# Heads of a decoder's projection passes and attention: split first loads, reordered loads and transposes

### What is the reference?

```python
mod = cond @ ada_w[l] + ada_b[l]
sh1, sc1, g1, sh2, sc2, g2 = split(mod, 6)
h = x * (1 + sc1) + sh1
# layer 0
proj = h @ w_in                         # q, k | v, output gate | gates
# end of layer 0
y = ybuf[dest] * weight                 # two experts per token, summed
x = layer_norm(ALPHA * x + (1 + g2) * y, ln_g, ln_b)
kv = x @ b_w_kv
k_sh, v_sh = rope(kv[:, :, 0], positions), kv[:, :, 1]
# layer 1, three branches
q = rope(h @ w_q, positions)
o = softmax(q k^T in a band) v
```

### Which lines change?

The first 512 tokens of the query-key pass are loaded in four pieces of two row groups each, and copied, subtracted and awaited piece by piece. In "vo" the first load of modulation weights is issued behind the first row store, amid the weight pieces, and the next pass's weights are loaded in step 1 of the loop instead of ahead of it. In the key pass the rest of the first weight pieces waits for the first gathered sum; the rotation table is loaded later and awaited by the first rotation; ScalarE and VectorE split weights of banks 1 and 2 after the split of tile 0; and TensorE transposes tile 1 behind all three banks of tile 0. In the attention the first four blocks of q, k and v are loaded ahead of the rest.

```diff
@@ project_qk
+                            pe.wait_ge(first_lo, k // WK + 1)
...
+                def first_rows_hi(g):
+                    act.wait_ge(first_in[g], 16)
+                    rows = slice(g * WK, (g + 1) * WK)
+                    nc.scalar.activation(hT[:, 0, 0, rows, :], full[:, rows, :], ACT.Copy).then_inc(first_hi, 1)
...
-                load(0)
+                for g in range(NP):
+                    act.dma_start(full[:, g * WK:(g + 1) * WK, :], d["hT"][g * WK:(g + 1) * WK, :, 0:MACRO].rearrange("k p t -> p k t")).then_inc(first_in[g], 16)
                 for g in range(NP):
                     fw.wait(act, g, 4)
                     rows = slice(g * WK, (g + 1) * WK)
                     nc.scalar.activation(ws[:, 0, rows, 0:QK], fw.w[:, g, :, :], ACT.Copy).then_inc(whi_ready, 1)
-                rows_hi(0, 0)
+                    if g:
+                        first_rows_hi(g - 1)
+                first_rows_hi(NP - 1)
...
-                weights_lo(slice(0, QK), 0)
-                rows_lo(0, 0)
+                for g in range(NP):
+                    rows = slice(g * WK, (g + 1) * WK)
+                    dve.wait_ge(whi_ready, g + 1)
+                    nc.vector.tensor_tensor(ws[:, 1, rows, 0:QK], fw.w[:, g, :, :], ws[:, 0, rows, 0:QK], ALU.subtract).then_inc(wlo_ready, 1)
+                    dve.wait_ge(first_hi, g + 1)
+                    nc.vector.tensor_tensor(hT[:, 0, 1, rows, :], full[:, rows, :], hT[:, 0, 0, rows, :], ALU.subtract).then_inc(first_lo, 1)
@@ project
-        FIRST = {"vo": KD // WK, "k": KD // WK * NBK, "v": 2, "q": 2}[which]
+        FIRST = {"vo": KD // WK, "k": KD // WK, "v": 2, "q": 2}[which]
...
-                def weights():
+                def weights(since, until):
                     for n, (rows, cut) in enumerate(pieces):
-                        if n >= NPF:
+                        if n >= NPF and since <= n < until:
...
                         if first_layer and n == 2 * NPF:
                             store_rows(0, 0)
-                    if following:
+                            lm.sync_stages(sp)[0][0](0, 0)
+
+                def next_weights(c, j):
+                    if following and isinstance(c, int) and c == 1:
                         sp.wait_ge(wlo_ready, len(pieces))
                         fw.load(sp, following[0](), following[1])
...
                 if fused:
+                    sp.wait_ge(cb.ysum_ready, 1)
+                    weights(0, 2 * NPF)
                     cb_load(1, 1)
-                    weights()
+                    rotations()
+                    weights(2 * NPF, len(pieces))
...
-                skewed(pe, [(lambda c, j: bank(c, j, 0), 0)] + ([] if turned_in else [(transposes, 1)]) + [(lambda c, j: bank(c, j, 1), 0)]
-                       + ([(roped_transposes, -1)] if roped_out else []) + [(lambda c, j: bank(c, j, 2), 0)]
+                skewed(pe, [(lambda c, j: bank(c, j, 0), 0)] + ([] if turned_in else [(other_tiles(transposes) if fused else transposes, 1)]) + [(lambda c, j: bank(c, j, 1), 0)]
+                       + ([(roped_transposes, -1)] if roped_out else []) + [(lambda c, j: bank(c, j, 2), 0)] + ([(second_tile(transposes), 1)] if fused else [])
...
-                stages = combining[:1] + [(first_tile(split), 2), (later_tiles(split), 1)] if fused else [(split, 1), (rest_of_weights, 1)]
+                stages = combining[:1] + [(first_tile(split), 2), (rest_of_weights, 2), (later_tiles(split), 1)] if fused else [(split, 1), (rest_of_weights, 1)]
@@ attention
+        HEAD = 4
...
+                sp.dma_start(q[:, 0, 0:HEAD * P], d["qT"][0][:, 0:HEAD * P]).then_inc(first_in, 16)
+                sp.dma_start(k[:, 0, 0:HEAD * P], d["kT"][0][:, 0:HEAD * P]).then_inc(first_in, 16)
...
+                sp.dma_start(v[:, 0, 0:HEAD, :], by_block(d["v"][:, 0:OW], 0)[0][:, 0:HEAD, :]).then_inc(first_in, 16)
...
-                    if x.jj == 0:
+                    if x.n == 0:
+                        pe.wait_ge(first_in, 48)
+                    elif x.jj == (0 if x.hpi else HEAD // 2):
                         pe.wait_ge(in_sem[x.par], 16 * loads(x.hpi))
```

More of the change, by code:

```diff
@@ L342, in project_qk @@
         h_in, hi_ready, lo_ready = ph.sem("h_in"), ph.sem("hi_ready"), ph.sem("lo_ready")
+        first_hi, first_lo, first_in = ph.sem("first_hi"), ph.sem("first_lo"), [ph.sem(f"first_in{g}") for g in range(NP)]
         w_dram = d["a_w_in"][0].rearrange("(p k) n -> p k n", k=KD)
@@ L392, in step @@
                 def step(m, j):
-                    pe.wait_ge(hi_ready, m + 1)
-                    pe.wait_ge(lo_ready, m + 1)
+                    wait_from(pe, hi_ready, m)
+                    wait_from(pe, lo_ready, m)
                     for h in range(2 * AH):
@@ L407, in _ @@
             def _(act):
+                def first_rows_hi(g):
+                    act.wait_ge(first_in[g], 16)
+                    rows = slice(g * WK, (g + 1) * WK)
+                    nc.scalar.activation(hT[:, 0, 0, rows, :], full[:, rows, :], ACT.Copy).then_inc(first_hi, 1)
                 def rows_hi(m, j):
-                    act.wait_ge(h_in, 16 * m + 16)
+                    act.wait_ge(h_in, 16 * m)
                     wait_from(act, g_done, m - 1)
@@ L430, in step @@
                     if not (isinstance(m, int) and m == NM - 1):
-                        act.wait_ge(lo_ready, m + 1)
+                        if isinstance(m, int) and m == 0:
+                            act.wait_ge(first_lo, NP)
+                        else:
+                            act.wait_ge(lo_ready, m)
                         settle(act, waited)
@@ L450, in weights_lo @@
                         rows = slice(g * WK, (g + 1) * WK)
-                        raw = wst[:, rows, :] if before else fw.w[:, g, :, :]
-                        nc.vector.tensor_tensor(ws[:, 1, rows, cut], raw, ws[:, 0, rows, cut], ALU.subtract).then_inc(wlo_ready, 1)
+                        nc.vector.tensor_tensor(ws[:, 1, rows, cut], wst[:, rows, :], ws[:, 0, rows, cut], ALU.subtract).then_inc(wlo_ready, 1)
                 def rows_lo(m, j):
-                    dve.wait_ge(hi_ready, m + 1)
+                    dve.wait_ge(hi_ready, m)
                     nc.vector.tensor_tensor(hT[:, j, 1, :, :], full[:, :, :], hT[:, j, 0, :, :], ALU.subtract).then_inc(lo_ready, 1)
-                weights_lo(slice(0, QK), 0)
-                rows_lo(0, 0)
+                for g in range(NP):
[4 more added lines that the diff above has]
+                    nc.vector.tensor_tensor(hT[:, 0, 1, rows, :], full[:, rows, :], hT[:, 0, 0, rows, :], ALU.subtract).then_inc(first_lo, 1)
                 weights_lo(slice(QK, WC), NP)
@@ L2115, in project @@
         w_rows = w_dram.rearrange("(p k) n -> p k n", k=KD)
-        NC_IN = 1 + roped_out + 2 * modulated
-        FIRST = {"vo": KD // WK, "k": KD // WK * NBK, "v": 2, "q": 2}[which]
+        NC_IN = 1 + 2 * modulated
+        cs_in = ph.sem("cs_in")
+        FIRST = {"vo": KD // WK, "k": KD // WK, "v": 2, "q": 2}[which]
         pieces = [(slice(k, k + WK), slice(g * CH, (g + 1) * CH)) for g in range(NBK) for k in range(0, KD, WK)]
@@ L2149, in consts, with rotations @@
                         lm.sync_start(sp)
+                def rotations():
                     if roped_out:
-                        sp.dma_start(cs[:, :, :, :].rearrange("p a c e -> p (a c e)"), d["cs"]).then_inc(c_in, 16)
+                        sp.dma_start(cs[:, :, :, :].rearrange("p a c e -> p (a c e)"), d["cs"]).then_inc(cs_in, 16)
                 if fused:
@@ L2202, in _ @@
                     load(1, 1)
-                    weights()
+                    rotations()
+                    weights(0, len(pieces))
                     stages = [(lambda c, j: None if isinstance(c, int) and c < 2 else load(c, j), 3)]
                 if lm:
-                    stages += lm.sync_stages(sp)[:1]
+                    lm_load, lm_lead = lm.sync_stages(sp)[0]
+                    stages += [(later_tiles(lm_load) if first_layer else lm_load, lm_lead)]
                 if first_layer:
                     stages += [(lambda c, j: None if isinstance(c, int) and c == 0 else store_rows(c, j), 1)]
-                skewed(sp, stages + ([(store_rows, 1)] if fused else []) + [(store_roped, -1) if roped_out else (store, 0)] + (lm.sync_stages(sp)[1:] if lm else []))
+                skewed(sp, stages + ([(store_rows, 1)] if fused else []) + [(store_roped, -1) if roped_out else (store, 0)] + (lm.sync_stages(sp)[1:] if lm else []) + [(next_weights, 0)])
                 if fused:
@@ L2252, in roped_transposes, with second_tile, other_tiles @@
                         ins.then_inc(rt_ready, 1)
-                skewed(pe, [(lambda c, j: bank(c, j, 0), 0)] + ([] if turned_in else [(transposes, 1)]) + [(lambda c, j: bank(c, j, 1), 0)]
-                       + ([(roped_transposes, -1)] if roped_out else []) + [(lambda c, j: bank(c, j, 2), 0)]
+                def second_tile(stage):
```

(24 more changed lines are left out.)

### What does the profiler show before the change?

One profiled execution on the slowest core, in us unless ns is written; L12 is line 12 of the kernel. 1 busy time (PEld: TensorE's weight loads), 2 busy tenths in 40 slices (PEclk: granted clock), 3 DMA queues, 4 the chain that ended last, 5 costly groups with the idle time before them and its releaser, 6 DMA issues. The chain is left out here.

```text
span 4341.7 us, 53941 instructions
## 1 busy us (share of the span) xinstructions
PE 3820.0 (88%) x17338; PEld 2823.4 (65%) x17338; DVE 2163.3 (50%) x4777; ACT 1434.4 (33%) x3066; POOL 500.1 (12%) x457
## 2 busy tenths in 40 slices
PE   6999797979779999967998989979996959999990
PEld 3888675868645555546886767868785735555550
DVE  4222313865445555546754333225436845555557
ACT  2222213622233333331212113226574433333334
POOL 0010000000001111114530003321000001111103
PEclk8999897989879999988998999989997969999995
DMA  7343314633179999975547533234355349999988
GB/s 253 126 135 116 127 69 140 197 132 103 56 270 391 389 391 389 390 288 186 180 125 229 170 128 92 72 108 144 119 168 169 129 172 388 392 388 391 388 319 324
DMA packets 651696, 949.09 MB, mean 219 GB/s; under 512 B 31977, under 2 KB 522361, under 8 KB 630309
## 3 DMA queue, kind: packets, MB, share of 16 engines
q1 hardware_dynamic: 596570, 770.89, 51.6%
q0 software_dynamic: 27360, 99.63, 5.9%
q10 hardware_dynamic: 27632, 76.87, 4.5%
HBM read 745.37 MB, written 201.93 MB: 218 GB/s over the span
## 5 line engine op out<-in xcount | busy, mean ns | idle before, releaser
L1533 PE MATMUL ex_gu<-ex_wgu,ex_hT 128*128 128x512 f32 x2016 | 910.7, 595 | 6.9 <-ACT ex_hT L1588 6.9
L1533 PEld LDWEIGHTS ex_gu<-ex_wgu,ex_hT 128*128 128x128 f32 x2016 | 374.8, 191 | 383.8 <-issue 369.5
L1665 DVE TENSOR_TENSOR ex_wds<-ex_wd,ex_wds 128x2048 fp32r<-128x2048 f32 x126 | 288.9, 2293 | 248.2 <-ACT ex_wds L1595 248.2
L1551 PE MATMUL ex_acc<-ex_wds,ex_aT 128*128 128x512 f32 x1512 | 385.7, 404 | 7.7 <-DVE ex_aT L1661 7.7
L2242 PE MATMUL pvo_mm<-pvo_ws,pvo_hT 128*128 128x512 f32 x1536 | 362.0, 395 | 8.7 <-POOL pvo_hT L2393 8.7
L2242 PEld LDWEIGHTS pvo_mm<-pvo_ws,pvo_hT 128*128 128x128 f32 x1536 | 289.1, 190 | 72.9 <-POOL pvo_hT L2393 9.6
L1610 ACT ACTIVATE ex_sg<-ex_gu 128x256 f32<-128x256 f32 x126 | 48.5, 385 | 828.5 <-PE ex_gu L1533 828.5
L1551 PEld LDWEIGHTS ex_acc<-ex_wds,ex_aT 128*128 128x128 f32 x1512 | 278.3, 191 | 65.5 <-DVE ex_aT L1661 8.1
L982 PE MATMUL am_acc<-am_ws,am_yT 128*128 128x512 f32 x1152 | 293.2, 410 | 20.8 <-issue 15.0
L2242 PE MATMUL pq_mm<-pq_ws,pq_hT 128*128 128x512 f32 x1152 | 270.1, 395 | 21.4 <-POOL pq_hT L2393 21.4
L2242 PE MATMUL pv_mm<-pv_ws,pv_hT 128*128 128x512 f32 x1152 | 270.1, 395 | 15.7 <-DVE pv_hT L2366 13.0
(11 more groups left out here) (355 smaller groups left out, 5373.7 us busy)
## 6 DMA issues: line engine op xcount, KB each, us to landing
ex_wgu<-in_moe_w_gate_dram SPq DMA_DIRECT2D x126, 1024.0 KB, 8.9
ex_wgu<-in_moe_w_up_dram SPq DMA_DIRECT2D x126, 1024.0 KB, 12.2
ex_wd<-in_moe_w_down_dram SPq DMA_DIRECT2D x126, 1024.0 KB, 6.4
ybuf_scratch<-ex_y ACTq DMA_DIRECT2D x126, 512.0 KB, 6.5
pv_m_w<-in_ada_w_dram SPq DMA_DIRECT2D x16, 1536.0 KB, 7.8
pvo_r_w<-in_ada_w_dram SPq DMA_DIRECT2D x32, 512.0 KB
vo_scratch<-pvo_vo SPq DMA_DIRECT2D x16, 1024.0 KB, 3.9
x_scratch<-am_x SPq DMA_DIRECT2D x32, 512.0 KB, 2.9
```

The source lines that it names most:

```text
L1533: ins = nc.tensor.matmul(gu[j][:, :, :], hT[:, j, k, :], wgu[:, jw, k, :, :], start=(k == 0), stop=(k == KD - 1))
L1551: ins = nc.tensor.matmul(acc[half][:, :], aT[:, hi_a, k, :], wds[:, j, hi_w, k, half * CH:(half + 1) * CH], start=(k == 0 and n == 0), sto ...
L1665: nc.vector.tensor_tensor(wds[:, j, 1, :, :], wd[:, j, :, :], wds[:, j, 0, :, :], ALU.subtract).then_inc(wlo_ready, 1)
```

### What were the times without the change?

| | us |
|---|---|
| median of 3 runs | 4338.2 |
| lowest, highest | 4337.43, 4338.21 |
| profiled execution's own time | 4343.49 |
| its span | 4341.7 |
| TensorE matmul busy | 3820.0 (88%) |
| VectorE busy | 2163.3 (50%) |
| ScalarE busy | 1434.4 (33%) |
| GpSimd busy | 500.1 (12%) |

### What did the forecast say?

The kernel was taken as mostly limited by TensorE, idle where the change acts. Four heads, 7 + 10 + 4.5 + 4 = 25.5 us, taken as 24, gave 4314 us, range 4306 to 4325.

### Faster or slower?

About level: a run takes 0.49% less time than it did.

| | before | after |
|---|---|---|
| median of 6 runs, us | 4338.2 | 4318.9 |
| lowest to highest, us | 4335.53 to 4342.25 | 4315.69 to 4326.18 |
| ratio, 95% interval | | 0.9951 [0.9941, 0.9961] |
| span of the profiled execution, us | 4341.7 | 4316.7 |
| TensorE matmul busy, us | 3820.0 | 3826.5 |

The changed kernel is 0.49% faster: 19.3 us by the medians, 21.3 us by the ratio (4338.2 x 0.0049). TensorE's busy time is the same within 0.2%, so what went is idle time. Where it went is read pass by pass. The length of a pass is the time from its first load (for the first pass, the start of the span) to the first load of the next; the boundary between the key and the value pass and that between the value and the query pass are taken at the load of the identity matrix, the second load of a pass, 0.4 us later.

The account below looks back on a forecast made before the run.

Parts of the forecast that it names:

- Query-key pass, forecast 10 us: Query-key head: with four pieces TensorE starts near 457, not 467.92, and finishes the first product near 464.5, not 475; 10 us gained.
- First pass, forecast 7 us: First pass: modulation weights arrive by the weight splits' end, remaining pieces 4 us later; tile 1 starts near 82, not 89.46.
- Key pass, forecast 4.5 us: Key pass: first combine some 18 us earlier, mostly given back behind the remaining weights; 4.5 us gained.
- the step that was to leave a gain: Key pass: combine of tile 1 at 1967.5 instead of 1972.07, then the same chain to tile 1's first product; 4.5 us.
- Attention, forecast 4 us: Attention: with a third of 3 MB scores start near 2917, not 2923.45; third group's data about 2924, not 2928; 4 us.
- The feared outcome: Key pass: late weights stall tile 0's three banks, tile 1's combine 15 us later; first pass's slow issues 8 us; 4342 us.

### Why was the prediction right, and where its steps failed?

The main cause of the measured gain of 19.3 us is that idle time of TensorE at the heads of two passes went away, 9.8 us in the query-key pass and 7.0 us in the first. Splitting the first load, copy and subtraction of the query-key pass into four pieces is the largest part: with that alone in the old kernel the time fell by 9.7 us, from 4342.2 to 4332.5 us (ratio 0.9977 [0.9967, 0.9987]), and with that alone undone in the changed kernel the pass went from 216.7 back to 226.3 us. The earlier modulation loads in the first pass are the second, 7.0 us between the means of eight traces: 440.4 to 442.5 us with them in five and 447.6 to 448.8 us without them in three. One of the three had all other new lines of the projection function that bear on the key pass, and still took 448.5 us. No run had the earlier loads alone, so what they are worth in the whole kernel's time was not measured.

- **Query-key pass, forecast 10 us.** The chain of a 2 MB load, one copy and one subtraction was said to shrink to the last quarter of each behind the landing, with the first matmul near 457 in the old count, 8.2 us after the pass's first load. It came 8.1 us after it (450.67 - 442.54), the pass lost 9.8 us, and almost none of it was taken back later: its lengths with the new code lie within 0.4 us (216.5 to 216.8).
- **First pass, forecast 7 us.** The early issue was said to bring the modulation weights before VectorE wants them, and to delay the remaining weight pieces by 4 us. The wait of 11.15 us went, the last weight split moved from 67.53 to 73.05, by 5.5 us, and the pass lost 7.0 us. The mechanism held; the delay was sized 1.5 us too small for this trace and 0.5 us for the mean of eight (67.7 to 72.1), and the other four traces of the new code started tile 1 at 82.2 to 83.0, near the 82 forecast.
- **Key pass, forecast 4.5 us.** Most of the 18 us by which the first combine comes earlier was said to be given back, since the combine of tile 1 stands behind the remaining weights. The first combine did come earlier, by 20.2 us, and all of it was given back. So the step that was to leave a gain failed: the combine of tile 1 was to begin near 1967.5 instead of 1972.07, and it begins 44.0 us after the pass's first load in the changed kernel (1957.90 - 1913.94) and 44.3 us before (1972.07 - 1927.75); over two traces of the old code and four of the new the mean is 44.1 us with either. The pass is still 5.5 us shorter on average, so the size was right by luck, with a wrong step behind it.

  The traces show where it came from instead. From that combine to tile 1's first product it took 21.7 and 20.9 us with the old code and 18.3 to 19.0 us with the new, 2.7 us less on average. Of this, some 1.7 us is one VectorE step of the normalising, which took 3.25 and 2.74 us with the old code, where GpSimd's sum of gathered rows ran beside it, and 1.27 us with the new, where that sum had ended (first fence below); that the one slows the other was not tried. Another 2.2 us is the wait of the next transposes for the copies of the tile before, 3.13 and 2.51 us with the old code and 0.1 to 1.2 us with the new.

  The new code took 359.4, 365.0, 368.0 and 365.3 us in four traces, the old 371.0 and 368.9. What sets the difference between traces of one code is mostly whether TensorE waits ahead of the first rotated transposes, which GpSimd releases: it waited 3.9 to 4.8 us in the three longer ones and not at all in the shortest. With only the order of the transposes undone tile 1's first product came 65.1 us after the first load, with only the loads undone at 67.0 us, with both changes at 61.8 to 63.7 us and with neither at 64.7 to 66.0 us, so the earlier start needs both. But the passes with one half undone took 366.0 and 362.8 us, which lies within the repeats, so which half brings the gain of the whole pass stays open.
- **Attention, forecast 4 us.** The scores were to start 6 us earlier, with a third of the 3 MB loaded ahead, and the third group 4 us earlier. What is loaded ahead is a quarter (776 of 3104 KB); the scores start 4.6 us earlier (7.7 against 12.3 us after the first load), the third group 3.2 us (13.9 against 17.1). What was missed is the clock. TensorE idles 1.43 to 1.62 us ahead of the third group in all four traces of this code. In two of them it then runs two groups at 0.50 of full speed, 2.08 us for eight score matmuls instead of 1.14, and the attention takes 356.6 us, longer than the 355.4 us before; in the other two it is at full speed at once, and the attention takes 352.0 and 352.1 us. The mean gain is 1.1 us instead of 4.

  The granted clock rose 4.5 and 5.2 us after the first score in the short ones, before the third group began, and 16.1 and 15.8 us after it in the long ones. Filling the gap with extra matmuls gave 352.0 us in one trace, with the rise at 4.5 us, and in the three traces of the old attention, which has no such gap, it came at 3.3 to 4.8 us. So the late rise appears only where the gap is; that fits an effect of the gap but doesn't prove it, since two of the four traces with it rose early too. The Trainium skill, "TensorE: Matmul & The Clock Gate", section "What's actually happening", says that the activity window behind the clock runs freely and doesn't start with the kernel, so that the moment of the rise varies, by half a microsecond either way as it puts it; the traces agree that one code with one gap gave different moments, but theirs lie over 10 us apart. No run here places the gap against that window.
- **Not forecast: the value pass, +2.3 us.** Its only change is that the next pass's weights are loaded in step 1 of the loop. The loads behind them in the queue thereby moved forward: the first modulation weights are issued 24.6 us after the pass's first load before and 16.5 us after. Tile 1 then waits longer for its banks, 4.2 us in all five traces of the new code against 2.7 to 3.4 us in the three of the old (second and third fence below). That the moved loads are what delays it was not tried.
- **Not forecast: the query pass, about -2.0 us.** The rotation table no longer stands ahead of the first tile, and the first product starts 11.7 to 12.2 us after the pass's first load in five traces of the new code against 13.5 to 14.9 us in three of the old. The pass's lengths, 315.0 to 318.0 us with the old code and 312.9 to 315.0 with the new, touch, so that all of this reaches the end is likely and not certain.

Timeline of the key pass, GpSimd's sum and the VectorE step behind the first store: two lines of the kernel before, then two of the changed kernel:

```profile
1986.00 2.39 POOL L1918 TENSOR_TENSOR pk_y<-pk_y 128x1024 f32<-128x1024 f32 x1 [7.01 <-DMA pk_y<-ybuf_scratch,pk_destb]
1986.22 3.25 DVE L1954 SCALAR_TENSOR_TENSOR pk_x<-pk_x,pk_mv,pk_norm 128x1024 f32<-128x1024 f32 x1
...
1967.81 2.34 POOL L1934 TENSOR_TENSOR pk_y<-pk_y 128x1024 f32<-128x1024 f32 x1 [4.36 <-DMA pk_y<-ybuf_scratch,pk_destb]
1971.39 1.27 DVE L1970 SCALAR_TENSOR_TENSOR pk_x<-pk_x,pk_mv,pk_norm 128x1024 f32<-128x1024 f32 x1
```

Timeline of the kernel before, value pass (tile 1's first product and the first load of modulation weights) and query pass (the first step that waited for the constants):

```profile
2322.86 0.63 SPq L1811 DMA_DIRECT2D pv_m_w<-in_ada_w_dram  x1
...
2326.76 18.21 PE L2242 MATMUL pv_mm<-pv_ws,pv_hT 128*128 128x512 f32 x72 [2.73 <-ACT pv_vo L2309]
...
2600.90 0.17 DVE L2342 TENSOR_SCALAR pq_cols<-pq_cols 128x8 f32<-128x8 f32 x1 [4.76 <-DMA pq_cs<-cs_scratch]
```

The same of the changed kernel:

```profile
2289.46 0.61 SPq L1827 DMA_DIRECT2D pv_m_w<-in_ada_w_dram  x1
...
2302.36 18.24 PE L2269 MATMUL pv_mm<-pv_ws,pv_hT 128*128 128x512 f32 x72 [4.23 <-ACT pv_vo L2342]
...
2573.53 0.17 DVE L2375 TENSOR_SCALAR pq_cols<-pq_cols 128x8 f32<-128x8 f32 x1 [1.71 <-DMA pq_cols<-mod_scratch]
```

The idle time ahead of tile 1 in the value pass grew from 2.73 to 4.23 us, and the wait for the rotation table in the query pass (4.76 us) became one of 1.71 us for the modulation columns.

The forecast of 4314 us, with a range of 4306 to 4325, lies 4.9 us from the measured 4318.9. Its terms summed to 25.5 us; the passes' means sum to 23.1 us, because the attention gave about 3 us less and the value pass took 2.3 us, against 2.0 us from the query pass and 1.0 us more in the key pass. That the total came so near is therefore in part luck: two terms missed and two passes were not in the sum. The feared outcome, 4342 us with the combine of tile 1 pushed back by 15 us and the first pass's slow issues taking another 8, did not come: that combine kept its place, and the first pass gained 7.0 us with the issues' delay in it.

### What carries over to other kernels?

A head in which load, copy and subtraction of one large block follow one another is worth cutting into pieces even where the pass behind it takes 200 us: here four pieces gave back 9.8 of the 11 us by which TensorE started earlier. Where a first stage is let go early on part of its data, look at when the rest lands; the two slow traces of the attention, with a second gap while TensorE was still at half clock, lost more than the early start had brought, while the two fast ones did not. And compare passes over several traces before a pass's gain is put down to the change: one code's key pass ranged over 8.6 us here, nearly as much as the largest gain looked for.

### What was not expected of the hardware?

The granted clock of TensorE behind one and the same gap of about 1.5 us came out at 0.50 or at full from trace to trace, worth 4.6 us in the attention (356.6 against 352.0). In the key pass, TensorE's wait for the release behind GpSimd's rotated sum was 3.6 to 4.8 us in six of eight traces and nothing in two, and the sum itself is not what was late. In the kernel before, its second operation ended at 2009.83 (2007.97 + 1.86), but the transposes were let go at 2014.36, when GpSimd also went on, at 2014.44, behind a gather that it had issued ahead of the sum. Timeline of that place, three lines of the kernel before and the same three of the changed kernel:

```profile
2005.14 1.01 POOL L1913 DMA_INDIRECT pk_y<-ybuf_scratch,pk_destb  x1 [0.30 <-issue]
2007.97 1.86 POOL L2401 TENSOR_TENSOR pk_roped<-pk_part 128x768 f32<-128x768 f32 x1
2014.44 2.36 POOL L1918 TENSOR_TENSOR pk_y<-pk_y 128x1024 f32<-128x1024 f32 x1 [4.61 <-DMA pk_y<-ybuf_scratch,pk_destb]
...
1985.09 0.94 POOL L1929 DMA_INDIRECT pk_y<-ybuf_scratch,pk_destb  x1 [0.30 <-issue]
1987.86 1.84 POOL L2436 TENSOR_TENSOR pk_roped<-pk_part 128x768 f32<-128x768 f32 x1
1990.46 2.57 POOL L1934 TENSOR_TENSOR pk_y<-pk_y 128x1024 f32<-128x1024 f32 x1 [0.75 <-DMA pk_y<-ybuf_scratch,pk_destb]
```

The release is the end of a drain, an instruction of GpSimd that stands behind the sum. In seven of the eight traces the drain ended 0.1 us after that gather landed; in the eighth the gather landed before the sum ended, and the drain ended 0.2 us after the sum. The gather took 7.7 to 10.2 us from issue to landing in the six traces with a wait and 5.1 us in the two without. So in no trace did the release come before the gather had landed. That it waits for the gather is read from these times and was not tried with the gather moved, and why the gather takes 5 us or 8 to 10 stays open.
